# Tail and filler order of a hybrid attention + PEER layer on eight cores: one reciprocal moved, expert weights per token, final norm and store in halves

### Which function is being tuned?

```python
def _rms(x, g):
    xf = x.astype(jnp.float32)
    y = xf * lax.rsqrt(jnp.mean(xf * xf, axis=-1, keepdims=True) + EPS)
    return (y * g.astype(jnp.float32)).astype(x.dtype)
...
    q = _heads(_rms(cq, g_q) @ w_q_b, MLA_HEADS)      # the "query norm" of branch B
...
        act = jax.nn.gelu(jnp.einsum('td,thkd->thk', hb, u[ib]), approximate=False)
        return jnp.einsum('thk,thkd->td', gb * act, v[ib])
...
    x = x + gt2 * _rms(_peer(h2, lp), lp['g_post_ffn'])   # the final norm
```

### What does the change do?

`FILL_CQ` goes from 20 to 23, so DVE's wait for the query norm stands behind 50 fillers instead of 47. `BATCH` is gone: dsum, Gelu and the weighing are done for each token by itself, right after its dot products, and `add_rows` is two tokens behind `spread` instead of three (`LAG`). ACT takes one square root of a constant before the last `add_rows`. The final norm is split by banks: ACT squares bank 1, then bank 0, while DVE multiplies bank 0 by `gate2`, then bank 1; each waits for the other's first half. PE adds the two partial sums by accumulation. After the reciprocal DVE computes each half of `out` with one instruction, and SP stores each half by itself.

```diff
-FILL_CQ = 20
+FILL_CQ = 23
...
-BATCH = 2
+LAG = 2
...
-            sp.wait_ge(out_ok, 1)
-            sp.dma_start(a["out"], M.out[:, :, :]).then_inc(out_st, 16)
-            sp.wait_ge(out_st, 16)
+            for j in range(2):
+                sp.wait_ge(out_ok, j + 1)
+                sp.dma_start(a["out"][:, j, :], M.out[:, j, :]).then_inc(out_st, 16)
+            sp.wait_ge(out_st, 32)
...
-            for b in range(OWN // BATCH):
-                act.wait_ge(dsum_ok, b + 1)
-                ts = slice(BATCH * b, BATCH * b + BATCH)
-                act.activation(M.eact[:, ts], M.dsum[:, ts], ACT.Gelu).then_inc(gelu_ok, 1)
+            for t in range(OWN):
+                act.wait_ge(dsum_ok, t + 1)
+                act.activation(M.eact[:, t:t + 1], M.dsum[:, t:t + 1], ACT.Gelu).then_inc(gelu_ok, 1)
+            act.activation(M.root[:, 4:5], M.eps[:, 0:1], ACT.Sqrt)
             act.wait_ge(pv_ok, OWN)
-            act.activation(M.zn[:, :, :], ps[:, 0:2, :], ACT.Square, accum_out=M.ss[:, 3:4]).then_inc(sq_ready, 1)
+            for j, step in ((1, 0), (0, 1)):
+                if step:
+                    act.wait_ge(f_n, 1)
+                act.activation(M.h2[:, j, :], ps[:, j, :], ACT.Square, accum_out=M.ss[:, 3 + step:4 + step]).then_inc(sq_ready, 1)
             act.wait_ge(ssum_mm, 4)
...
-            def weigh(b):
-                ts = slice(BATCH * b, BATCH * b + BATCH)
-                dve.wait_ge(gelu_ok, b + 1)
...
+            def weigh(t):
+                dve.wait_ge(gelu_ok, t + 1)
+                dve.tensor_tensor(M.wz[:, t, t:t + 1], M.eact[:, t:t + 1], M.gateT[:, t:t + 1], ALU.mult).then_inc(wz_ok, 1)
...
-                if t % BATCH == BATCH - 1:
-                    dve.wait_ge(dot_ok, 2 * t + 2)
-                    ts = slice(t - BATCH + 1, t + 1)
-                    dve.tensor_tensor(M.dsum[:, ts], M.dots[:, ts, 0], M.dots[:, ts, 1], ALU.add).then_inc(dsum_ok, 1)
-                if t % BATCH == 0 and t:
-                    weigh(t // BATCH - 1)
+                dve.wait_ge(dot_ok, 2 * t + 2)
+                dve.tensor_tensor(M.dsum[:, t:t + 1], M.dots[:, t, 0:1], M.dots[:, t, 1:2], ALU.add).then_inc(dsum_ok, 1)
+                weigh(t)
...
-            weigh(OWN // BATCH - 1)
-
+
+            dve.wait_ge(pv_ok, OWN)
+            dve.wait_ge(gate2_ok, 2)
+            for j in range(2):
+                if j:
+                    dve.wait_ge(sq_ready, 4)
+                dve.tensor_tensor(M.zn[:, j, :], ps[:, j, :], M.gate2[:, j, :], ALU.mult).then_inc(f_n, 1)
             dve.wait_ge(root_ok, 4)
             dve.reciprocal(M.rs[:, 3:4], M.root[:, 3:4]).then_inc(rs_ok, 1)
             dve.wait_ge(rs_ok, 4)
-            dve.wait_ge(gate2_ok, 2)
-            dve.scalar_tensor_tensor(M.zn[:, :, :], ps[:, 0:2, :], M.rs[:, 3:4], M.gate2[:, :, :], ALU.mult, ALU.mult).then_inc(f_n, 1)
-            dve.wait_ge(f_n, 1)
-            dve.tensor_tensor(M.out[:, :, :], M.x1[:, :, :], M.zn[:, :, :], ALU.add).then_inc(out_ok, 1)
+            dve.wait_ge(f_n, 2)
+            for j in range(2):
+                dve.scalar_tensor_tensor(M.out[:, j, :], M.zn[:, j, :], M.rs[:, 3:4], M.x1[:, j, :], ALU.mult, ALU.add).then_inc(out_ok, 1)
...
-                pe.wait_ge(wz_ok, t // BATCH + 1)
+                pe.wait_ge(wz_ok, t + 1)
...
-                if t > BATCH:
-                    add_rows(t - BATCH - 1)
-            for t in range(OWN - BATCH - 1, OWN):
+                if t >= LAG:
+                    add_rows(t - LAG)
+            for t in range(OWN - LAG, OWN):
                 add_rows(t)
-            pe.wait_ge(sq_ready, 4)
-            square_sum(3, 2)
+            pe.wait_ge(sq_ready, 5)
+            for i in range(2):
+                t = pe.matmul(ps[:, 2, 0:1], M.halves[:, :], M.ss[:, 3 + i:4 + i], start=(i == 0), stop=(i == 1))
+            t.then_inc(ssum_mm, 1)
```

More of the change, by code:

```diff
@@ L829, in _ @@
             dve.memset(M.wz[:, :, :], 0.0).then_inc(wz_zero, 1)
-            def weigh(b):
-                ts = slice(BATCH * b, BATCH * b + BATCH)
-                dve.wait_ge(gelu_ok, b + 1)
-                diagonal = M.wz[:, :, :].rearrange("p t s -> p (t s)")[:, BATCH * b * (OWN + 1):(BATCH * (b + 1) - 1) * (OWN + 1) + 1:OWN + 1]
-                dve.tensor_tensor(diagonal, M.eact[:, ts], M.gateT[:, ts], ALU.mult).then_inc(wz_ok, 1)
+            def weigh(t):
+                dve.wait_ge(gelu_ok, t + 1)
+                dve.tensor_tensor(M.wz[:, t, t:t + 1], M.eact[:, t:t + 1], M.gateT[:, t:t + 1], ALU.mult).then_inc(wz_ok, 1)
             dve.wait_ge(gateT_ok, 1)
```

### What does the profiler show before the change?

One profiled execution on the slowest core, in us unless ns is written; L12 is line 12 of the kernel. 1 busy time (PEld: TensorE's weight loads), 2 busy tenths in 40 slices (PEclk: granted clock), 3 DMA queues, 4 the chain that ended last, 5 costly groups with the idle time before them and its releaser, 6 DMA issues.

```text
span 1190.3 us, 9895 instructions; the slowest of 8 cores (1179.8 to 1190.3 us)
## 1 busy us (share of the span) xinstructions
PE 993.3 (83%) x4025; PEld 432.1 (36%) x4025; DVE 428.0 (36%) x708; ACT 110.3 (9%) x236; POOL 128.2 (11%) x135
## 2 busy tenths in 40 slices
PE   0689899999999959999999977759777767777775
PEld 0333334554433313345466323124333323333332
DVE  4800175562233240231111102755434443344333
ACT  4211102000000100222111001100000000000001
POOL 2000000000000000000000000053233323232310
PEclk9878899888899979999999897868998998999998
DMA  9999998979869799799956999999999999999996
GB/s 277 343 340 332 294 342 297 310 289 323 325 253 341 282 297 324 271 331 346 334 203 232 328 347 346 343 305 342 344 329 338 343 334 336 344 332 338 342 334 242
DMA packets 55949, 376.45 MB, mean 316 GB/s; under 512 B 6736, under 2 KB 7648, under 8 KB 15072
## 3 DMA queue, kind: packets, MB, share of 16 engines
q1 hardware_dynamic: 35856, 239.89, 58.7%
q0 software_dynamic: 18464, 134.25, 33.0%
q10 hardware_dynamic: 1584, 1.68, 0.5%
HBM read 375.27 MB, written 0.52 MB: 316 GB/s over the span
## 4 chain that ended last, share of the span: by engine, by line
PE 52%; DMA 41%; DVE 3%; SPq 1%; ACT 1%; issue 1%; another core or an unknown queue 1%; POOL 0%; ACTq 0%; DVEq 0%
DMA u<-peer_u,idx 24%; PE ps L890 10%; PE ps L986 9%; PE ps L932 9%; PE ps L1028 7%; DMA w<-mod 5%; DMA v<-peer_v,idx 3%; DMA w<-va 3%; DMA w<-wq 2%; DMA w<-wo 2%; PE ps L1162 2%; DMA w<-gt 2%; PE ps L1192 2%; DVE u L847 2%; PE ps L1314 2%; PE ps L903 1%
## 5 line engine op out<-in xcount | busy, mean ns | idle before, releaser
L847 DVE SCALAR_TENSOR_TENSOR u<-u,ps 128x1024 f32<-128x1024 f32 x128 | 151.5, 1219 | 222.0 <-DMA u<-peer_u,idx 203.6
L1304 PE MATMUL ps<-h_hi,ident_r 128*128 128x512 f32 x256 | 124.1, 485 | 94.7 <-DVE u L847 93.7
L597 DVE SCALAR_TENSOR_TENSOR acc<-w,c,acc 128x2048 f32<-128x2048 f32 x56 | 131.5, 2349 | 130.7 <-DMA w<-ada 114.6
L348 POOL DMA_INDIRECT u<-peer_u,idx x64 | 60.0, 937 | 862.0 <-DVE idx L815 770.6
L1314 PE MATMUL ps<-v,wz 128*64 128x512 f32 x512 | 135.2, 653 | 3.9 <-DMA v<-peer_v,idx 3.4
L1304 PEld LDWEIGHTS ps<-h_hi,ident_r 128*128 128x128 f32 x256 | 53.0, 207 | 178.0 <-DVE u L847 167.5
L1305 PE MATMUL ps<-h_lo,ident_r 128*128 128x512 f32 x256 | 113.3, 443 | 0.0
L986 PE MATMUL ps<-x_kv,w 128*128 128x448 f32 x256 | 112.5, 606 | 0.0
L1028 PE MATMUL ps<-w,x_kv 128*128 128x512 f32 x192 | 93.0, 622 | 8.0 <-DMA w<-va 8.0
L890 PE MATMUL ps<-w,h_own 128*64 128x512 f32 (+1 forms) x384 | 87.4, 598 | 5.9 <-DMA w<-gate 5.8
L348 POOL DMA_INDIRECT v<-peer_v,idx x64 | 59.9, 937 | 157.1 <-PE ps L1314 151.4
(11 more groups left out here) (241 smaller groups left out, 710.9 us busy)
## 6 DMA issues: line engine op xcount, KB each, us to landing
w<-ada SPq DMA_DIRECT2D x48, 1024.0 KB, 12.3
w<-gate SPq DMA_DIRECT2D x32, 1024.0 KB, 15.6
w<-mod SPq DMA_DIRECT2D x20, 1024.0 KB, 21.6
w<-wo SPq DMA_DIRECT2D x16, 1024.0 KB, 16.9
w<-wq SPq DMA_DIRECT2D x16, 1024.0 KB, 27.9
w<-mod SPq DMA_DIRECT2D x16, 768.0 KB, 12.7
w<-ka SPq DMA_DIRECT2D x8, 1024.0 KB, 11.1
w<-qa SPq DMA_DIRECT2D x8, 1024.0 KB, 9.1
```

What stands on the lines that cost most here:

```text
L348: pool.indirect_dma_start(slots[t % len(slots)][:, :], None, a[src], bass.IndirectOffsetOnAxis(ap=M.idx[:, t:t + 1], axis=0)).then_inc(ld[ ...
L597: dve.scalar_tensor_tensor(M.acc[:, section, :], M.w[:, PLACE[at]:PLACE[at] + D], M.c1[:, k:k + 1], M.acc[:, section, :], ALU.mult, ALU.ad ...
L847: dve.scalar_tensor_tensor(rows, rows, 1.0, psf[:, 512 * b:512 * b + 1024], ALU.mult, ALU.mult, accum_out=M.dots[:, t, j:j + 1]).then_inc( ...
L1304: pe.matmul(out, pick, M.h2_hi[:, j, :], start=True, stop=False)
```

### How long did it take before?

| | us |
|---|---|
| median of 3 runs (1200.84 to 1201.74) | 1200.85 |
| the profiled execution, its own time | 1192.09 |
| its span, on the slowest core (core 3) | 1190.3 |
| spans of cores 0 to 7 | 1189.8, 1179.8, 1181.4, 1190.3, 1190.0, 1182.4, 1180.0, 1187.0 |
| PE busy / DVE busy / ACT busy / POOL busy (core 3) | 993.3 / 428.0 / 110.3 / 128.2 |
| bytes moved by DMA (core 3) | 376.45 MB, mean 316 GB/s |

### What happened to the run time?

New time over old: 0.9925, so faster.

| | kernel before | changed kernel |
|---|---|---|
| median of the runs compared | 1201.3 us (1200.84 to 1203.09, 4 runs) | 1194.99 us (1190.98 to 1219.16, 4 runs) |
| profiled execution: time, span | 1192.09, 1190.3 | 1194.74, 1192.9 |

The ratio changed to before is 0.9925, with a 95% interval of 0.9898 to 0.9952: 9.0 us faster, between 5.8 and 12.3. The ratio is taken from the fast runs alone, those in which neither die is held behind the other at a lower granted clock, while the changed kernel's median holds two that aren't fast; the medians are 6.3 us apart.

A forecast was written before the change was run, and what follows sets the result against it. The prediction took the DMA stream as the bound, with a hole at the query norm. Hole 7.2, tokens 0, end 1.5 and store 0.4 sum to 9.1 us off the 1200.85 median: 1191.7 us, range 1187.0 to 1196.5.

The forecast's parts named there:

- The hole and its cause: Query norm: DVE's wait ahead of filler 48 holds gate 2's ring place, so DMA runs dry; 50 fillers close it.
- The size, 7.2 us: Query norm: va 5 comes 8.3 us earlier on core 3, 3.9 on core 2; core 3's last byte 7.2 us earlier.
- the sharing that I named: Gathers to the end: neighbouring cores share bandwidth, 334 GB/s each together and 446 alone, so part of the gain is lost.
- Tokens, 0 us: Token loop: token-by-token weights and LAG 2 cost nothing, u rows still releasing the dot products; 0, -1 to +1 us.
- rival D: Token loop: add_rows ahead of the spread delays dot products and gathers 0.9 us a token, up to 58 us slower; chance 0.03.
- The end: Final norm and store: first square to last store issue 1.5 us less than 5.49, the store's way 0.4 us less.
- The absolute time: Whole kernel: the profiled execution's gain is carried over to the median of runs, 8.8 us above it, giving 1191.7 us.
- Core 3's L1213 less than 6 us earlier: Before the output projection: if the hole is gone but this line gains under 6 us, the prediction is wrong.
- Slow and fast cores closer than 10 us: Across cores: a sign named in advance that the forecast holds, a distance under 10 us.
- A (nothing given back): Query norm hole: closes and the whole gain, 10 us, arrives at the end; 1189.0 us, chance 0.16.
- B (only the fast core's 3.9): Query norm hole: closes only in part, gaining 3.9 us; 1195.0 us, chance 0.12.
- C (nothing): Query norm hole: another SP wait holds gate 2 or va 5, so only the end gains; 1199.0 us, chance 0.04.

The follow-up runs named there:

- e1: Kernel before with 50 fillers instead of 47 ahead of the query norm's reciprocal; pairs without a long low-clock stretch 1165.9 us against 1173.2.
- e4: Changed kernel with fillers set back from 50 to 47; pairs without a long low-clock stretch 1170.3 us, kernel before 1173.2.
- e5: Kernel before with 48 fillers instead of 47 ahead of the reciprocal; pairs without a long low-clock stretch 1165.2 us against 1171.9.
- e10: Changed kernel with 48 fillers instead of 50; pairs with one low-clock stretch until about 210 us 1176.9 us against 1176.8.
- e2: Kernel before with only the new end (split norm, early table load, split store); pairs without a long low-clock stretch 1170.9 us against 1173.2.
- e3: Kernel before with only the new token loop (weights token by token, LAG 2); pairs without a long low-clock stretch 1173.3 us against 1173.2.
- e8: Kernel before with only the early square root that loads the table; first square to store issue 4.65 us instead of 5.49.
- e9: Changed kernel run again unaltered; pairs with one low-clock stretch until about 210 us 1176.8 us, kernel before 1186.7.
- e11: Changed kernel with 54 fillers instead of 50; pairs with one low-clock stretch until about 210 us 1176.4 us against 1176.8.

### Why was the prediction right or wrong, step by step?

**The hole and its cause: right.** Holding gate 2 behind filler 48 made the hole; e1, e4 and e5 show it from three sides. The 28.3 us from va 4 to va 5 came out as 28.1 in the changed kernel and 28.0 in e1. One detail was idle: the places of gt2_dve behind fillers 49 and 50, which I had counted as needed in the same breath, are worth nothing that e10 can see.

**The size, 7.2 us: right for the slower core's shift, off for its neighbour's.** I took 8.3 us for core 3 and 3.9 for core 2 from an execution whose clock kept changing until 340. With an even clock va 5 follows va 4 after 36.9 to 37.3 us on the slower cores of the pairs of e4 and after 32.8 to 35.7 us on the faster ones, and after 27.6 to 29.4 us in e1. So the slower core gains 8.5 us in the mean and the faster one 6.1. At the line before the output projection the slower cores of pairs in A begin at 625.2 us (median of 12 pairs of e2, e3 and e4; 623.5 to 627.1) and at 616.4 in e1 (three pairs, 615.2 to 619.2): 8.8 us carried. The span fell by 7.3. So about 1.5 us were given back and not 1.1. That 7.2 came so near to 7.3 is in part luck: with 8.5 and 6.1 the same sum gives about 8 us. It also took 446 GB/s for all of 1168.1 to 1178.2, where that stretch has 406 in the mean. The figures that the prediction gives from the Trainium skill, HBM Reference, stand in its section Specifications (TRN2); the rows stay with 334.

**How it is given back: the rows are in line with the sharing that I named; nothing was run to take the sharing away.** With the old fillers the faster core of a pair ended its loading first and the other then had more. Stretches near the last byte, e3, core 0 and then core 1:

```profile
1156.00:1160.00 4.00, 1.83 (x8) 0.57 (x8) 2.25 (x6) 0.20 (x1) 0.00 (x0) 1.00 0.98 412
...
1156.00:1160.00 4.00, 3.88 (x16) 1.15 (x12) 0.00 (x0) 0.08 (x1) 0.00 (x0) 0.85 0.02 6
```

In e1 core 0's last full stretch, 1145 to 1150, had 328 GB/s while core 1 still had 293, and both were done by 1153. The size of it isn't settled: from the line before the output projection to the span's end the slower cores in A take 549.5 to 550.2 us in e1 and 546.2 to 551.6 in e3, 1.2 us more in the mean for e1, within the scatter of e3.

**Tokens, 0 us: the price right, the waits wrong.** I wrote that u rows would stay the releaser of the dot products. They did not; PE became it. What rival D described did happen: PE stands at v rows ahead of the spreads. Its price did not come: the DMA share stayed at 0.99, and even LAG 1 costs only 1.6 us.

**The end: right.** 5.49 to 4.05 us is 1.44 less against 1.5 forecast, the store's way 3.1 to 2.6 against 0.4 less. e2 measured 2.3 to 2.4 us in all against 1.9. Of the 1.44, e8 gives 0.84 to the table load.

**The sum: 9.1 forecast**; e9 measured 9.9 and 8.7, the comparison of runs 9.0. The single parts add up: 7.3 + 2.3 - 0.1 = 9.5.

**The absolute time: 1191.7 forecast, 1194.99 measured, inside the range.** The step that was off is the one that carried the gain over to the median of runs. The profiled execution of before (a reading that changes until 340 us, a span at the upper edge of B) and its median (C) were different cases, and I took the 8.8 us between them as a constant.

**Tests that I had named.** "Core 3's L1213 less than 6 us earlier" turned out to be no test: it is at 612.7 now instead of 645.8, most of it clock (618.4 on core 3 of e4, with the hole and an even clock). "Slow and fast cores closer than 10 us" holds within a pair (2.8 us between cores 6 and 7, 8.1 between 4 and 5) and fails across pairs. I had no case in which the cores of one execution differ by the place of a low-clock stretch.

**Rivals.** A (nothing given back) would have brought the fill alone the 8.8 us carried to the output projection, or the 10 that I had put there; e1 measured 7.3, and e5 6.7 to 8.8. That speaks against 10, but doesn't exclude 8.8. B (only the fast core's 3.9) and C (nothing) are excluded by e1. D's mechanism is there without its price.

### What carries over to other kernels?

When SP waits long in the midst of a ring, ask which instruction holds the one place it wants, and move that one: one filler ahead of a wait gave what three and seven gave, though the wait itself stayed at 18.9 us. Before two profiles are subtracted, lay their granted clock side by side by stretch; if it differs, compare distances between landmarks, or many cores' spans in groups, and not the slowest core. A wait that changes places in a loop need not cost anything: with the transfer share at 0.99 throughout, it cost nothing with two tokens of lag and 1.6 us with one. Look at that share before at the wait.

### What did the runs show of the hardware?

**Pairs of cores share a clock history.** In each of the 14 profiled executions both cores of a pair have their low stretches at nearly the same places. Other pairs of the same execution can have them elsewhere or not at all (in the changed kernel, 440 to 480, cores 0 to 5 read 1.00 and cores 6 and 7 0.81), but need not differ: in e9 and e10 all four pairs have one until about 210, and in e3 and e4 none has any. In such a stretch the granted clock reads 0.81 for every single microsecond (core 6 of the changed kernel, 470 to 490), which is neither 1.2 GHz (0.50) nor 2.4 (1.00). The price depends on the place. First e9, core 4, then e11, core 6: each with one stretch of its low clock and, in a second fence, the first and last start of the line before the output projection.

```profile
160.00:200.00 40.00, 40.00 (x92) 14.03 (x93) 18.45 (x8) 1.99 (x7) 0.00 (x0) 0.81 0.91 316
```

```profile
L1216 PE MATMUL ps<-mod_rows,ident x24: 592/592/642, 632.6 to 644.3; 128*64 128x512 f32 x24
```

```profile
440.00:480.00 40.00, 40.00 (x129) 15.10 (x126) 5.98 (x8) 0.60 (x1) 0.00 (x0) 0.81 0.78 257
```

```profile
L1216 PE MATMUL ps<-mod_rows,ident x24: 592/592/642, 657.1 to 668.8; 128*64 128x512 f32 x24
```

Without such a stretch the slower core gets there at 616.4; with one until 210 us at 632.6; with that one and another from about 430 to 590 at 657.1, some 25 us more. PE was busy for 157.0 of the 160 us from 430 to 590; 0.19 of 160 us would be 30 us (an estimate from the reading alone), so most of it arrived.

**Open: the closed hole may call such stretches up.** Pairs above group C are 16 of 304 in the kernels with the hole (before, e2, e3, e4, e8) and 61 of 280 in those without, and on each of the three chips the share is higher without it. As the pairs of a run aren't independent, runs with at least one such pair are the better count: 12 of 76 and 41 of 70. A stretch at 0.81 through 440 to 560 behind 1.00 at 360 to 400 was in 5 of the 36 profiled pairs without the hole and in none of the 20 with it. On chip 7 the median over all runs was 1204.3 us for the changed kernel and 1199.0 for the one before, the opposite sign to the comparison above. The counts show that the two go together; the runs don't show why, and nothing was tried that moves the stretches without moving the hole. Whoever is timed by the slowest of eight cores gets the 9 us within each group and may lose some of it to worse groups.
